# State-space tables moved into the token loads, modulation rows split, and attention maps combined on TensorE

## The diff under test

In the opening, the loads of the state-space inputs are queued ahead of the tokens, and the constants behind them; VectorE and ScalarE work out the small tables before the token loop; the scaling of B and the first group of P operators come behind the loop, ahead of the modulation rows. Only modulation rows 0 to 3 are computed there; rows 4 and 5 (the gate) go into rounds 2 and 3 of the first stage, and their weights are queued later. The permutation constant lies in H until it is converted.

In attention, VectorE no longer adds the scaled second map to the first. It scales a 128x128 identity by the unit's factor instead, and TensorE transposes and adds in one accumulation: the first map's block times the identity plus the second map's block times the diagonal matrix, into f32 banks. A long unit's ten blocks go in three rounds (banks 6, 7, 6), each evicted by ScalarE, where there were two of bf16.

```diff
+def rounds(kind):
+    return [(0, 6, 0, 2)] if kind else [(0, 6, 0, 4), (1, 7, 4, 4), (2, 6, 8, 2)]
...
         def a_t(i):
             h, t, kind = unit(i)
-            q.wait_ge("A", i)
-            for r in range(1 if kind else 2):
-                b = 6 + r
+            q.wait_ge("dg", i)
+            for r, b, k0, n in rounds(kind):
                 take(b)
-                for k in range(2 if kind else 5):
-                    kb = 5 * r + k
-                    mm = e.transpose(K.bankb(b)[:, k * 128:(k + 1) * 128], K.Pm[i % 2][0][:, kb * 128:(kb + 1) * 128], K.identb[:])
+                for k in range(n):
+                    ks = slice((k0 + k) * 128, (k0 + k + 1) * 128)
+                    po = K.bank(b)[:, k * 128:(k + 1) * 128]
+                    e.matmul(po, lhsT=K.Pm[i % 2][0][:, ks], rhs=K.identb[:], start=True, stop=False)
+                    mm = e.matmul(po, lhsT=K.Pm[i % 2][1][:, ks], rhs=K.dg[i % 2][:], start=False, stop=True)
...
         def pv(i):
             take(6)
-            q.wait_ge("ATv", i, 0)
...
-                if k == 5:
-                    q.wait_ge("ATv", i, 1)
+                if k % 4 == 0:
+                    q.wait_ge("ATv", i, k // 4)
...
         def comb(i):
-            P0, P1 = K.Pm[i % 2][0][:, 0:n], K.Pm[i % 2][1][:, 0:n]
-            e.scalar_tensor_tensor(out=P0, in0=P1, scalar=K.cmb[:, c:c + 1], in1=P0, op0=ALU.mult, op1=ALU.add).then_inc(*q.up("A", i))
+            if i >= 2:
+                q.wait_ge("AT", i - 2, 0 if unit(i - 2)[2] else 2)
+            e.tensor_scalar_mul(out=K.dg[c][:], in0=K.identb[:], scalar1=K.cmb[:, c:c + 1]).then_inc(*q.up("dg", i))
...
 # ScalarE's order in the opening
-    q.wait_ge("bglu")
-    ln_in()
     prep_tables()
     prep_powers()
+    ln_in()
+    q.wait_ge("bglu")
...
 # VectorE's order in the opening (prep_b: the end of prep_small, from the wait for B on)
+    prep_small()
     q.wait_ge("ident")
     e.tensor_copy(out=K.identb[:], in_=K.identf[:]).then_inc(*q.up("identb"))
+    ln_in()
     q.wait_ge("psw")
...
-    ln_in()
-    prep_small()
-    for n in range(6):
+    prep_b()
+    p_ops(0)
+    for n in range(4):
         mod_v(0, n)
...
 # TensorE, first stage (mod_v follows in VectorE's round); six rows in the opening become four
             m_op(gq)
+            if gq in (2, 3):
+                mod_row(0, gq + 2)
...
 # GpSimd's weight loads
-    for n in range(6):
+    for n in range(4):
+        load(("wmod", 0, n), dr["wmod"][0, n], 8, 512, ("mod", 0, n))
+    load(("wq", 0), dr["win_e"][4], 8, 512, ("qk", "q", 3, 2))
...
+    load(("wu", 0), dr["win_e"][0], 8, 512, ("um", 0, 7, 1))
+    load(("wq", 1), dr["win_e"][5], 8, 512, ("qk", "q", 7, 2))
+    load(("wu", 1), dr["win_e"][1], 8, 512, ("um", 1, 7, 1))
+    for n in (4, 5):
         load(("wmod", 0, n), dr["wmod"][0, n], 8, 512, ("mod", 0, n))
...
 # SyncE: log_dt, lam_re, lam_im, lq, ident, tokens 0 to 3, B, bias rows 0 to 3, tokens 4 to 11 (each behind xn, tt - 4), then the constants, C, masks, bias rows 4 and 5
```

More of the change, by code:

```diff
@@ L106, in __init__ @@
         self.identb = sb("identb", [128, 128], BF16)
-        self.pswf = sb("pswf", [128, 128], F32)
+        self.pswf = self.H[:, 0:256].bitcast(F32)
         self.pswb = sb("pswb", [128, 128], BF16)
@@ L127, in __init__ @@
         self.cmb = sb("cmb", [128, 2], F32)
+        self.dg = [sb(f"dg{i}", [128, 128], BF16) for i in range(2)]
         self.ssq = sb("ssq", [128, 2, 12], F32)
@@ L197, in __init__ @@
         self.fm = [Y[:, 24576 + i * 1536:26112 + i * 1536] for i in range(2)]
-        self.mrow0 = [Y[0:2, 12288 + i * 1024:13312 + i * 1024].bitcast(F32) for i in range(6)]
+        self.mrow0 = [Y[0:2, c:c + 1024].bitcast(F32) for c in (12288, 13312, 14336, 15360, 16384, 27648)]
         self.mrow1 = [Y[0:2, 17408 + i * 1024:18432 + i * 1024].bitcast(F32) for i in range(2)]
@@ L260, in take, with bank3, mod_row @@
                 q.wait_ge(*lab)
-    def mod_row(l, n, b):
+    turn = [0]
+    def bank3(*lab):
+        b = turn[0] % 3
+        turn[0] += 1
+        K.table[("bank",) + lab] = b
+        take(b)
+        return b
+    def mod_row(l, n, b=None):
+        if b is None:
+            b = bank3("mod", l, n)
         wv = K.wview(("wmod", l, n), 8, 512)
@@ L297, in ln @@
             q.wait_ge("hTB", l, kt)
[L299 to L307, removed]
     def rot(r):
@@ L778, in w_ev @@
             q.wait_ge("sW", gq - 1)
-        else:
-            q.wait_ge("gw", 0, 4)
-            q.wait_ge("gw", 0, 5)
         for ri in range(2):
@@ L930, in exps @@
             if i >= 2:
-                q.wait_ge("AT", i - 2, 0 if unit(i - 2)[2] else 1)
+                q.wait_ge("AT", i - 2, 0 if unit(i - 2)[2] else 2)
             if t == 0 and m == 0 and h >= 2:
@@ L942, in at_ev @@
                 q.wait_ge("pv", i - 2)
-            for r in range(1 if kind else 2):
-                n = 2 if kind else 5
+            for r, b, k0, n in rounds(kind):
                 q.wait_ge("AT", i, r)
-                copy(K.AT[i % 2][:, 5 * r:5 * r + n, :].rearrange("q t n -> q (t n)"), K.bankb(6 + r)[:, 0:128 * n], "ATv", i, r)
+                copy(K.AT[i % 2][:, k0:k0 + n, :].rearrange("q t n -> q (t n)"), K.bank(b)[:, 0:128 * n], "ATv", i, r)
         def o_ev(i):
@@ L1101, in mod_v @@
         q.wait_ge("bmod", l, n)
-        b = n if l == 0 else 7
+        b = 7 if l else n if n < 4 else K.bk("mod", 0, n)
         e.tensor_tensor(out=K.mrow(l, n), in0=K.bank(b)[0:2], in1=K.mrow(l, n), op=ALU.add).then_inc(*q.up("modv", l, n))
@@ L1153, in prep_small @@
         q.wait_ge("lq")
-        lprod = K.T[0][:, 0:128].rearrange("q (a n) -> q a n", a=2)
-        q.wait_ge("xn", 0, 11)
+        lprod = K.zz[:].rearrange("q r g l -> q (r g l)")[:, 0:128].rearrange("q (a n) -> q a n", a=2)
         tt(lprod[:, 0, :], K.lq[:, 0, :], K.lq[:, 1, :], ALU.mult)
@@ L1203, in prep_small, with prep_b @@
             tt(S[o], t3, S["den"], ALU.mult)
+    def prep_b():
+        S = K.sm
+        q.wait_ge("xn", 0, 11)
         q.wait_own()
@@ L1288, in first_stage @@
         for gq in range(8):
-            p_ops(gq)
+            if gq:
+                p_ops(gq)
             rope(4 * gq)
@@ L1296, in first_stage @@
                 m_ev(gq - 1)
+            if gq in (2, 3):
+                mod_v(0, gq + 2)
         m_ev(7)
@@ L1384, in comb @@
             h, t, kind = unit(i)
-            n = 256 if kind else 1280
             q.wait_ge("ex", i, 0)
@@ L1514, in fno @@
                                    op0=ALU.add, op1=ALU.mult).then_inc(*q.up("fy", i))
+    prep_small()
     q.wait_ge("ident")
     e.tensor_copy(out=K.identb[:], in_=K.identf[:]).then_inc(*q.up("identb"))
+    ln_in()
     q.wait_ge("psw")
-    e.tensor_copy(out=K.pswb[:], in_=K.pswf[:]).then_inc(*q.up("pswb"))
+    e.tensor_copy(out=K.pswb[:], in_=K.pswf).then_inc(*q.up("pswb"))
     q.wait_ge("subg")
@@ L1593, in pool_program @@
     e.memset(K.mhalf[:], -0.5).then_inc(*q.up("mhalf"))
+    for n in range(4):
+        load(("wmod", 0, n), dr["wmod"][0, n], 8, 512, ("mod", 0, n))
+    load(("wq", 0), dr["win_e"][4], 8, 512, ("qk", "q", 3, 2))
     e.dma_start(out=K.ropeC, in_=dr["ropeC"]).then_inc(*dma.up("ropeC", "ropeC"))
     e.dma_start(out=K.ropeS, in_=dr["ropeS"]).then_inc(*dma.up("ropeS", "ropeS"))
-    for n in range(6):
+    load(("wu", 0), dr["win_e"][0], 8, 512, ("um", 0, 7, 1))
+    load(("wq", 1), dr["win_e"][5], 8, 512, ("qk", "q", 7, 2))
+    load(("wu", 1), dr["win_e"][1], 8, 512, ("um", 1, 7, 1))
+    for n in (4, 5):
         load(("wmod", 0, n), dr["wmod"][0, n], 8, 512, ("mod", 0, n))
-    for n in range(2):
-        load(("wq", n), dr["win_e"][4 + n], 8, 512, ("qk", "q", 4 * n + 3, 2))
-        load(("wu", n), dr["win_e"][n], 8, 512, ("um", n, 7, 1))
     for n in range(2):
@@ L1773, in sp_program @@
     e.dma_start(out=K.cc[:], in_=dr["cond"]).then_inc(*dma.up("cc", "cc"))
-    e.dma_start(out=K.identf[:], in_=dr["ident"]).then_inc(*dma.up("ident", "ident"))
     e.dma_start(out=K.LDT, in_=dr["log_dt"]).then_inc(*dma.up("LDT", "LDT"))
-    for tt in range(4):
-        e.dma_start(out=K.xin[tt], in_=dr["xin"][tt * 128:(tt + 1) * 128, :]).then_inc(*dma.up(f"xin{tt}", "xin", tt))
     e.dma_start(out=K.LR, in_=dr["lam_re"]).then_inc(*dma.up("LR", "LR"))
@@ L1781, in sp_program @@
         e.dma_start(out=K.lq[:, i, :], in_=dr[nm].partition_broadcast(128)).then_inc(*dma.up("lq", "lq"))
[L1782 to L1785, removed]
+    e.dma_start(out=K.identf[:], in_=dr["ident"]).then_inc(*dma.up("ident", "ident"))
+    for tt in range(4):
+        e.dma_start(out=K.xin[tt], in_=dr["xin"][tt * 128:(tt + 1) * 128, :]).then_inc(*dma.up(f"xin{tt}", "xin", tt))
+    for nm, t in (("BR", K.B[0]), ("BI", K.B[1])):
+        e.dma_start(out=t, in_=dr[{"BR": "b_re", "BI": "b_im"}[nm]]).then_inc(*dma.up(nm, nm))
+    for n in range(4):
         bmod(0, n)
@@ L1789, in sp_program @@
```

(14 more changed lines are left out.)

## The computation

```python
m = silu(cond) @ w_mod + b_mod; shift, scale, gate = split(m, 3)
h = _ln(x) * (1 + scale) + shift
u_a, z_a, q, k, v, z_b = split(h @ w_in)
# S5 branch: tables from lam, dt, B, C; a bidirectional diagonal scan
dt = exp(log_dt); mag = exp(lr * dt); ar = mag * cos(li * dt); ai = mag * sin(li * dt)
# fr, fi from ar, ai, lr, li;  bbr = fr * br - fi * bi;  bbi = fr * bi + fi * br
# differential attention, 8 heads of two maps
s = einsum('bqhmd,bkhmd->bhmqk', q, k) * DH ** -0.5
p = softmax(s); a = p[:, :, 0] - lam * p[:, :, 1]
o = einsum('bhqk,bkhe->bqhe', a, v)
# output projection, post-LayerNorm; the odd layer mixes tokens by a 2-D Fourier transform
```

## The kernel as it stood

| | |
|---|---|
| median time of 3 runs | 2286.08 us (2282.81 to 2372.52) |
| profiled execution: time, span of its slowest core | 2300.02 us, 2298.5 us |
| PE busy | 1518.3 us (66%) |
| PE weight loads | 776.6 us (34%) |
| VectorE busy | 1290.5 us (56%) |
| ScalarE busy | 790.8 us (34%) |
| chain that ended last | PE 39%, VectorE 34%, issue 11%, ScalarE 6%, DMA 6% |

### One profiled run, no edit

One profiled execution on the slowest core, in us unless ns is written; L12 is line 12 of the kernel. 1 busy time (PEld: TensorE's weight loads), 2 busy tenths in 40 slices (PEclk: granted clock), 3 DMA queues, 4 the chain that ended last, 5 costly groups with the idle time before them and its releaser, 6 DMA issues.

```text
span 2298.5 us, 26207 instructions; the slowest of 8 cores (2269.6 to 2298.5 us)
## 1 busy us (share of the span) xinstructions
PE 1518.3 (66%) x7964; PEld 776.6 (34%) x7964; DVE 1290.5 (56%) x2478; ACT 790.8 (34%) x1551; POOL 84.0 (4%) x126
## 2 busy tenths in 40 slices
PE   0128788876911810277666666665937998999986
PEld 0023334333401500133333443333414444444433
DVE  0266564666876877538776677775872322111158
ACT  0252222223301600235766666664224332111111
POOL 0000000001200000010000000000000000000000
PEclk9658777877955965586565555556978999999998
DMA  8901322336900300077111122211361111222243
GB/s 146 190 32 33 79 67 77 108 108 160 192 26 15 107 21 0 24 164 131 35 32 45 29 48 42 49 44 37 101 154 41 19 28 30 47 38 40 43 144 128
DMA packets 81177, 164.22 MB, mean 71 GB/s; under 512 B 37448, under 2 KB 43336, under 8 KB 74384
## 3 DMA queue, kind: packets, MB, share of 16 engines
q0 software_dynamic: 23568, 61.82, 16.5%
q1 hardware_dynamic: 57472, 100.73, 13.6%
HBM read 169.37 MB, written 51.79 MB: 96 GB/s over the span
## 4 chain that ended last, share of the span: by engine, by line
PE 39%; DVE 34%; issue 11%; ACT 6%; DMA 6%; SPq 2%; DVEq 1%; POOL 0%; ACTq 0%; POOLq 0%
PE m_ps L696 7%; DVE m_q L1333 4%; DVE m_zz L1331 4%; DVE m_X L1335 4%; PE m_ps L611 4%; PE m_ps L685 4%; DVE m_X L1395 3%; PE m_ps L531 3%; DMA m_X<-xin 3%; DVE m_X L1132 3%; PE m_ps L515 3%; PE m_ps L648 3%; PE m_ps L457 2%; DVE m_nmx L1381 2%; DVE m_stats L1090 2%
## 5 line engine op out<-in xcount | busy, mean ns | idle before, releaser
L742 ACT ACTIVATE m_Y<-m_ps 128x640 bf16<-128x640 bf16 (+4 forms) x304 | 190.1, 654 | 391.1 <-PE m_ps L531 139.2
L1381 DVE TENSOR_REDUCE m_nmx<-m_ps 128x1 f32<-128x1280 f32 (+1 forms) x192 | 216.4, 1132 | 94.7 <-PE m_ps L515 57.5
L936 ACT ACTIVATE m_X<-m_ps,m_nmx 128x1280 bf16<-128x1280 f32 (+1 forms) x192 | 200.1, 1042 | 17.1 <-DVE m_nmx L1381 16.4
L515 PE MATMUL m_ps<-m_X 68*128 68x512 bf16 (+1 forms) x384 | 153.7, 535 | 40.4 <-ACT m_X L936 37.7
L696 PE MATMUL m_ps<-m_X,m_wr 128*128 128x512 bf16 x768 | 175.3, 382 | 2.4 <-DMA m_X<-m_U 2.4
L531 PE MATMUL m_ps<-m_identb,m_X 128*128 128x128 bf16 x704 | 86.8, 297 | 132.4 <-DVE m_X L1395 111.8
L481 PE MATMUL m_ps<-m_identf,m_X 128*96 128x128 f32 x8 | 2.8, 427 | 236.2 <-DVE m_X L1335 235.6
L1513 DVE SCALAR_TENSOR_TENSOR m_Y<-m_ps,m_bfno,m_X 128x512 bf16<-128x512 f32 x48 | 36.0, 751 | 216.5 <-PE m_ps L696 216.5
L742 ACT ACTIVATE m_X<-m_ps 128x128 f32<-128x128 f32 (+3 forms) x216 | 86.2, 426 | 131.1 <-PE m_ps L457 39.7
L531 PEld LDWEIGHTS m_ps<-m_identb,m_X 128*128 128x128 bf16 x704 | 65.7, 133 | 177.1 <-issue 176.9
L1395 DVE SCALAR_TENSOR_TENSOR m_X<-m_X,m_cmb 128x1280 bf16<-128x1280 bf16 (+1 forms) x96 | 114.8, 1196 | 10.1
(11 more groups left out here) (183 smaller groups left out, 2535.6 us busy)
## 6 DMA issues: line engine op xcount, KB each, us to landing
m_X<-xin SPq DMA_DIRECT2D x24, 512.0 KB, 8.2
m_wr<-wmod POOLq DMA_DIRECT2D x12, 1024.0 KB, 21.7
m_wr<-win_e POOLq DMA_DIRECT2D x12, 1024.0 KB, 12.0
m_wr<-win_o POOLq DMA_DIRECT2D x8, 1024.0 KB, 14.5
m_wr<-wfno POOLq DMA_DIRECT2D x8, 1024.0 KB, 10.0
nk<-m_X SPq DMA_DIRECT2D x24, 256.0 KB, 2.1
nv<-m_Y SPq DMA_DIRECT2D x24, 256.0 KB, 2.9
zs<-m_Y SPq DMA_DIRECT2D x16, 384.0 KB, 2.7
```

The costliest lines, as they stand in the source:

```text
L515: mm = e.matmul(K.bank(3 * m, 3)[:, c0:c0 + n], lhsT=Qt[0:68, qs], rhs=Kt[0:68, c0:c0 + n], start=True, stop=True)
L742: e.activation(out=out, in_=in_, func=AF.Copy, scale=scale).then_inc(*q.up(*label))
L936: e.activation(out=K.Pm[i % 2][m][:, 0:n], in_=K.bank(3 * m, 3)[:, 0:n], func=AF.Exp, bias=K.nmx[:, c:c + 1], scale=1.0, accum_out=K.Z[:, ...
L1381: e.reduce_max(out=K.nmx[:, c:c + 1], in_=K.bank(3 * m, 3)[:, 0:256 if kind else 1280], axis=AX.X, negate=True).then_inc(*q.up("nm", i, m))
```

## Expected

In the opening DMA was taken as the limit while tokens come in, VectorE afterwards; attention was priced by a long unit's loop and PE's granted clock. 2286 - 45 + 5 - 25 = 2221 us, range 2180 to 2262.

## Timing with the edit

The kernel now needs 2.2% less time.

The changed kernel takes 2234.43 us (median of 4 runs, 2230.6 to 2238.03) against 2285.26 us before: a ratio of 0.9776, 95% interval 0.9762 to 0.979, or 51 us less. In some executions the cores of one die run at a lower granted clock; medians are those of all runs, ratios leave the executions slowed by it out, and core 7, which the profile before shows, was slightly touched by it. The profiled execution's slowest core, core 3, spans 2233.1 us.

The account below looks back on a forecast made before the run.

Parts of the forecast that it names:

- 45 us less in the opening: Opening: table work into the token wait, two modulation rows out, fewer weights issued, first P operators before the transposes: 45 us.
- 5 us given back in the first stage: The two late modulation rows and their bank waits were to give back about 5 us.
- 25 us less in attention: Attention: a fuller TensorE gets part of a higher granted clock, 0.4 us from each of 64 long units, 25 us.
- that the table work, about 36 us, goes into the wait for tokens: Opening: VectorE's state-space table work, about 36 us of the stretch from 118.6 to 175.4 us, moves into the token wait.
- almost a wash at an unchanged clock: Attention's long unit: 1.56 us combination shrinks to perhaps 0.15 us; twenty matmuls for ten transposes add about 1.25 us.
- 0.4 us for each of 64 long units: Attention: gain taken per long unit, of 7.0 us before, from a fuller PE's higher granted clock; 25 us in all.
- The strongest way to end not faster: Attention: clock stays near 0.56, third eviction round adds 0.6 us per long unit, 38 us against 40 won: 2284 us.

## Looking back

### Why the prediction was right, and where its terms were off

The prediction was 2221 us: 45 us less in the opening, 5 us given back in the first stage, 25 us less in attention. Measured were 2234 us, 51 us less: 34 us in the opening, nothing given back, 18 us in attention. The direction and both places were right, and both gains were forecast too large. That the sum came so near is in part luck: without one wait that the prediction didn't see, the opening would have gained 58 us, more than forecast.

**The main cause is the opening, 34 of the 51 us.** The small state-space tables no longer stand between the last token tile and the transposes. From the last normalised tile to the first matmul that turns modulation rows into columns the chain went from 39.8 to 15.7 us. The loop over the token tiles ended 10 us earlier, since no weights travelled with the tokens any more: its waits for tiles took 4.3 to 4.8 us, where the first two had taken 21.6 and 19.9. The change to the opening alone, with attention as before, gave 32 us (ratio 0.9859, interval 0.9829 to 0.9888). What each of its parts gives by itself was not run.

**The step that was off there: that the table work, about 36 us, goes into the wait for tokens.** The tables measured 31.7 us before and 30.4 after; the scaling of B, 4.6 us, stayed behind the loop. And they didn't hide in the wait. They began with products of the four lq and lk vectors, from which attention's factor lambda is made and which had been queued at 2.9 to 5.3 us, behind nothing large on their own queue, and the last of which landed at 45.9 us among weights and tokens. The other inputs of the tables had landed by 21 us. So VectorE idled 25 us more, worked on the tables until 76 us, and only then looked at tokens; from 55 to 80 us DMA was busy 3% of the time, because the next tokens need buffers that the loop had not yet freed. The Trainium skill, "DMA: Bandwidth & Descriptors", section "Issuing engines are not separate DMA queues", says that transfers issued by different engines run on the same 16 DMA engines and interleave; the trace agrees (30 to 40 us for 32 KB while five weight tiles and the first tokens were on the way). The profile before showed the same vectors landing 42 us after their issue, and the prediction did not use it. With these products moved behind the token loop the first q projection came at 117.0 instead of 141.3 us and the kernel took 2211 us: 24 us of the opening hung on that one wait.

**The 5 us given back by the late modulation rows** didn't show in the stage: it took 361.2 us against 361.6. The two rows are on its chain, with 3.5 and 1.8 us for eight matmuls each, so the price was right. But the first P operators of the state-space branch, 6.3 us, had moved out of the stage into the opening, which repays about as much; no run has one without the other.

**Attention, almost a wash at an unchanged clock plus a clock gain of 25 us.** That the clock would rise was right: over the stage on core 3 it went from 0.57 to 0.68, and this pays by itself. With the old combination and ten matmuls that nobody reads added to each long unit, the clock rose to 0.65 and attention went from 540 to 526 us. What was mis-sized is each side of the wash. Without the second map's product, attention took 506 us at a clock of 0.53, lower than before: taking the combination off VectorE is worth 34 us even so, with the third eviction round paid. The second map's ten matmuls then give back 11 us (517 us, in the same opening), at a clock of 0.67 to 0.72. At the lower level the trace has them at 0.11 us each; 10 in each of 64 long units and 2 in each of 32 short ones would be 77 us there if all were on the loop, an estimate. No run held the clock, so what the change would do at an unchanged one stays open. A hint is in the traces: long units followed by a long one that ran wholly or nearly at the lower level (a mean granted clock up to 0.55 over the unit) took 6.19 us before and 5.98 after, 13 us over 64 of them; they are not the same units. The Trainium skill, "TensorE: Matmul & The Clock Gate", section "What's actually happening", says that the throttled state is the default and activity releases it. The run with idle matmuls agrees: more work, a higher clock, less time.

The size of 0.4 us for each of 64 long units was right where a long unit follows a long one, 6.23 to 5.83 us in the mean. The term missed the ends of each head's run of long units: from the last long unit to the first short one the time grew from 6.55 to 8.19 us, and from the last short one back to a long one it shrank from 5.78 to 4.71. With these, 25 us became 18. The rows that the forecast was worked out from were less typical than it took them for: a unit of 7.0 us belongs to the longest quarter, and the clock of 0.78 was that of core 7, where cores 0 to 5 had 0.85 to 0.87 in the same stretch.

**The strongest way to end not faster** was a clock that stays near 0.56 and a third eviction round that adds 0.6 us to a long unit. The clock didn't stay. The third round is on the loop (0.61 us of eviction ahead of it), but VectorE's combination, 1.56 us, is off it in the unit read from the changed kernel's chain, and over the stage VectorE's share of the chain fell from 32% to 13%.

### What to carry to other kernels

When work is moved ahead of a loop to hide in its waits, look up when each of its inputs lands, the smallest ones too: one early wait for 32 KB vectors cost 24 us, and most of the work behind it didn't need them. When work moves from a busy VectorE to a TensorE that waits, price it at the clock that the fuller TensorE will be granted, and try out the sign with matmuls that nobody reads. And take the length of a loop from all its rounds: the one unit read from each chain promised 1.2 us, the mean gave 0.4.

### What the runs showed of the hardware

Matmuls without any use made the kernel before faster: 704 more of them on a core took attention from 540 to 526 us, at a clock of 0.65 instead of 0.57, and the kernel to 0.9961 of its time (0.9931 to 0.999). The other way round, leaving out 704 useful ones shortened attention by only 11 us, while the median of the scores' matmuls rose from 417 to 627 ns. In both cases the number of matmuls alone said little about the time, since the granted clock moved with it.
